# The down matrices of eight expert sets, issued from ScalarE's queue

## What was changed

SyncE no longer issues the down matrices of sets 1 to 9. ScalarE issues them, each set's behind its two copies of the preceding set's down results. For this its loop over the sets is written out, so that the addresses are constants. The transfers go into ScalarE's own DMA queue. The semaphore that they raise is the same. The first set's down matrices and the last set's stay with SyncE.

```diff
@@ block.sync
             for n in range(4, 3 * LAST + 1):
-                sp.wait_ge(unit_used[2 * (n % 3) + 1], n // 3)
-                load_set(n % 3, n // 3)
+                if n % 3 < 2:
+                    sp.wait_ge(unit_used[2 * (n % 3) + 1], n // 3)
+                    load_set(n % 3, n // 3)
@@ block.scalar
-            with act.Fori(0, LAST) as t:
+            for t in range(LAST):
                 silu(t)
                 keep_xg(t + 1)
                 keep_y(t)
+                if t + 1 < LAST:
+                    for j, k in enumerate(members(t + 1)):
+                        act.dma_start(matrix_cols(2, j, 0, 2 * PIECE), wd_d[expert(k), :, :]).then_inc(matrix_full[2], 16)
             silu(LAST)
```

## The computation

```python
y = jnp.zeros_like(xt)
for e in range(N_EXPERTS):          # 32
    he = jax.nn.silu(xt @ w_gate[e]) * (xt @ w_up[e])     # [256,1024] @ [1024,512], twice
    y = y + combine[:, e:e + 1] * (he @ w_down[e])        # [256,512] @ [512,1024]
```

## Baseline

| what | before |
|---|---|
| median of 3 runs (lowest, highest) | 669.02 us (667.63 to 670.67) |
| the profiled execution: its time, its span | 668.21 us, 666.4 us |
| PE busy | 549.7 us (82%) |
| ACT busy | 108.5 us (16%) |
| bytes read from HBM | 221.59 MB |
| chain that ended last | PE 48%, DMA 41%, DVE 6% |
| of it, loads of the down matrices | 39% |
| one load of a down matrix: size, issue to landing | 2048 KB, 27.9 us |
| one load of a gate matrix, of an up matrix | 26.7 us, 27.6 us |

### Its profile

The page is one execution under the profiler, slowest core; times in us unless marked ns, Lnnn a source line. Parts: engine busy times, 40 slices in busy tenths (PEclk is TensorE's granted clock), DMA queues, the critical chain, the costliest instruction groups (busy, mean ns, idle before and its releaser), DMA issues.

```text
span 666.4 us, 10066 instructions
## 1 busy us (share of the span) xinstructions
PE 549.7 (82%) x4300; PEld 279.8 (42%) x4300; DVE 223.0 (33%) x430; ACT 108.5 (16%) x189; POOL 23.3 (3%) x66
## 2 busy tenths in 40 slices
PE   3999999988999999498697778969868588598684
PEld 2888787755447344123132232412414124124131
DVE  7899799877858211001010010100101001001013
ACT  2323631226224110000001000100010000000013
POOL 2043000000010000000000000000000000000000
PEclk9999999999998999888798798989889889798799
DMA  8963030471129899999999999999999999999992
GB/s 333 422 275 147 3 128 12 148 301 81 64 73 375 310 429 426 427 429 430 427 425 426 430 426 429 426 428 429 430 426 427 427 430 427 426 429 427 418 381 99
DMA packets 24204, 223.31 MB, mean 335 GB/s; under 512 B 3424, under 2 KB 3552, under 8 KB 10720
## 3 DMA queue, kind: packets, MB, share of 16 engines
q1 hardware_dynamic: 24160, 222.65, 80.6%
HBM read 221.59 MB, written 1.05 MB: 334 GB/s over the span
## 4 chain that ended last, share of the span: by engine, by line
PE 48%; DMA 41%; DVE 6%; issue 2%; ACT 1%; SPq 1%; DVEq 0%; ACTq 0%
DMA spread<-in_w_down 39%; PE banks L1106 15%; PE banks L679 11%; PE banks L906 4%; PE banks L1110 3%; PE banks L811 2%; PE banks L778 1%; DMA ring<-in_w_in 1%; SPq L462 1%; PE banks L1028 1%; PE banks L1044 1%; PE banks L1151 1%; PE banks L1065 1%; PE banks L1073 1%; PE banks L1052 1%
## 5 line engine op out<-in xcount | busy, mean ns | idle before, releaser
L1106 PE MATMUL banks<-ring,spread 128*32 x1216 | 153.8, 664 | 60.4 <-issue 49.7
L1106 PEld LDWEIGHTS banks<-ring,spread 128*32 128x32 f32 x1216 | 41.3, 120 | 171.7 <-issue 171.7
L1106 PE MATMUL banks<-spread 128*32 (+1 forms) x576 | 74.8, 678 | 25.9 <-DMA spread<-in_w_down 25.2
L1969 DVE TENSOR_TENSOR spread<-col,spread 128x256 f32<-128x256 f32 x22 | 9.3, 421 | 246.2 <-PE banks L1106 219.7
L679 PE MATMUL banks<-xs,ring 128*128 128x256 f32 x320 | 72.0, 382 | 0.0
L679 PEld LDWEIGHTS banks<-xs,ring 128*128 128x128 f32 x320 | 60.1, 190 | 11.0 <-issue 3.2
L1106 PEld LDWEIGHTS banks<-spread 128*32 128x32 f32 x576 | 20.2, 122 | 74.4 <-issue 74.4
L2008 DVE TENSOR_TENSOR spread<-banks,spread 128x512 f32<-128x512 f32 x11 | 11.6, 1057 | 113.0 <-PE banks L1106 103.4
L1073 PE MATMUL banks<-spread,lxp 128*128 128x512 f32 x80 | 37.0, 605 | 0.0
L1417 ACT COPY spread<-banks 128x512 f32<-128x512 f32 x20 | 11.7, 586 | 139.3 <-PE banks L1044 139.3
L1044 PE MATMUL banks<-spread,sml 128*128 128x128 f32 x160 | 31.9, 281 | 0.0
(11 more groups left out here) (406 smaller groups left out, 561.6 us busy)
## 6 DMA issues: line engine op xcount, KB each, us to landing
ring<-in_w_gate SPq DMA_DIRECT2D x29, 2048.0 KB, 26.7
ring<-in_w_up SPq DMA_DIRECT2D x29, 2048.0 KB, 27.6
spread<-in_w_down SPq DMA_DIRECT2D x28, 2048.0 KB, 27.9
ring<-in_w_in SPq DMA_DIRECT2D x11, 1024.0 KB, 18.6
ring<-in_w_gate SPq DMA_DIRECT2D x12, 512.0 KB, 7.3
ring<-in_w_up SPq DMA_DIRECT2D x6, 1024.0 KB, 29.2
spread<-in_w_down SPq DMA_DIRECT2D x5, 1024.0 KB, 20.5
spread<-in_w_out SPq DMA_DIRECT2D x1, 3072.0 KB, 10.7
```

Of the source, the lines that this page charges most:

```text
L1106: m_ = mm(out_bank[rows, :], lhs[:, c, rows], wt, start=c == 0, stop=c == last, tile_position=(0, TILE * k))
L1969: return tt(dst.rearrange("p b (x s) -> p b x s", x=4), iota32.unsqueeze(1).unsqueeze(1).broadcast_to([P, TB, 4, TILE]), rt[:, 128:224].re ...
```

## Expected

The prediction took full DMA engines (428 GB/s) to bound the expert sets; of a 3.5 us standstill at set 5, 1 to 3 us reach the end. Sum: 669.0 + 2.5 = 671.5 us, range 667 to 679 us.

## Timing with the edit

The edit cost 0.93% of the run time.

| kernel | median | lowest to highest | runs | ratio to before, 95% interval |
|---|---|---|---|---|
| before | 669.02 us | 667.21 to 671.39 | 7 | |
| changed | 675.25 us | 673.04 to 677.43 | 7 | 1.0093, 1.0073 to 1.0112 |

The change costs 6.2 us. It moves nine sets, 1 to 9, and not eight as the title has it: ScalarE issues 26 loads, three for each of eight sets and two for set 5. The profiled execution of the changed kernel has a span of 672.8 us (before: 666.4 us).

The account below looks back on a forecast made before the run.

Parts of the forecast that it names:

- The expert stage is bound by the DMA engines, and a second queue can't gain.: Expert sets: DMA share 1.01 at 428 GB/s, TensorE works 33.34 of 45 us; bytes and rate stay.
- ScalarE's issue comes about 1 us later than SyncE's.: Down loads in the expert sets: nearly idle ScalarE issues them about 1 us later than SyncE.
- Two queues get half each.: Expert sets: the down transfer in its own queue was assumed to take half the engines at once.
- The up matrices come as much as 15 us later, the down matrices about as before.: Expert sets: TensorE waits before up products instead of gate and down; down products end some 6 to 12 us later.
- The engines stand still for some 3.5 us at set 5.: Two-expert set 5: gate and up landed by 420, set 4's down products end near 420.5; later arrivals shift 3.5 us.
- Part of the shift is hidden at the end, and 1 to 3 us of it reach the end.: Program end: last gate products again end near 633; only last down matrices come about 3.5 us later, 1 to 3 reaching the end.
- likeliest verdict: Whole kernel: time within 0.5%, chance 0.50, against slower by over 0.5% at 0.42 and faster by over 0.5% at 0.08.

## Review

### Why the prediction was right, and what it sized too small

The main cause of the 6.2 us is a hole in the transfers at the set of two experts. The DMA engines, which otherwise move 428 GB/s through all expert sets, missed 5.7 us of transfers between 415 and 424 us, because everything issued had landed before TensorE had used the down matrices of set 4, the set before it, and so allowed the next load. With the down matrices of set 4 given back to SyncE's queue, and those of the other eight sets still with ScalarE, the hole was gone and the kernel took 669.56 us, 0.9 us over the kernel before. With a hole of 8.5 us made in a single queue, by letting SyncE wait longer before it loaded the pair's down matrices, the kernel before became 8.8 us slower.

- *The expert stage is bound by the DMA engines, and a second queue can't gain.* Right: with both queues active they moved 206 and 220 GB/s side by side, with one 428. Moving the down matrices of sets 5 to 9 alone gave 669.71 us beside 668.25, no gain.
- *ScalarE's issue comes about 1 us later than SyncE's.* It was less: ScalarE issued 0.1 us after the end of the products that freed the place, at 420.69, as its first copy began, and SyncE had been no faster before. The written-out loop alone took 668.9 us beside 668.25.
- *Two queues get half each.* Right where both had work, roughly: 188 and 242 GB/s in one stretch, 206 and 220 in another.
- *The up matrices come as much as 15 us later, the down matrices about as before.* Half right. In sets 6 to 9 TensorE waits about 12 us for the up matrices. In sets 1 to 4 it is the down matrices that are late, with waits of 8.5 to 10.3 us before them and about 2 us before the up products. The up matrices were well under way, with the engines to themselves from 366 to 376 us, before the down load started; the down load then shared with their rest and with the next gate load. Both orders make the down products end later, and that they ended at 420.6, where 420.5 was forecast, is in part luck: the forecast got there by late up matrices, the trace by late down matrices.
- *The engines stand still for some 3.5 us at set 5.* The mechanism was right, the size was off: 5.7 us. The forecast let the loads land by 420 and the engines stand still for 3.5 us from there. In the trace the rate falls from 415 on (393, 213, 82, 33 GB/s), is zero from 419 to 421, and is full again only near 424, though the issue is at 420.69.
- *Part of the shift is hidden at the end, and 1 to 3 us of it reach the end.* This is the step that failed: with 5.7 us of transfers missed the median rose by 6.2 us. TensorE did catch up on the last gate products (they ended at 634.3 us, after 633.3 before), as forecast. Of the last down matrices, which the forecast had at 3.5 us later, it let only a part reach the end and gave them no other cost. TensorE waited 2.46 us for them, and behind that wait the granted clock was 0.74 instead of 1.00, so that 48 products took 7.92 us instead of 5.63. That end is not the hole's alone. With the down matrices of sets 5 to 9 alone moved there was no hole, and still TensorE waited 1.34 us there, its 48 products took 6.96 us, and the kernel took 1.5 us more than before.

The forecast of 671.5 us was 3.7 us short of 675.25, inside its range: of the rise it had 2.5 us where 6.2 were measured. The range, 667 to 679 us, held no change at all too, so to fall in it says little for the mechanism; the hole in the trace says more. Its likeliest verdict, a change within 0.5%, was not what came: it was 0.93% slower.

What stays open is the size of the hole in the executions that have no trace. With the down matrices of sets 1 to 4 alone moved, the traced execution had a hole of 5.4 us and was the slowest of ten, with 675.06 us; the median rose by 3.0 us only (interval 1.8 to 4.2). With the first halves of set 5's down matrices loaded early, the traced execution had no hole and took 669.66 us, but the median was 671.86 us. In that trace the two queues had shared otherwise before the early halves were issued: TensorE waited 3.64 us before set 4's down products, and 9.20 us in the changed kernel. So the hole can differ between executions of one kernel, which would fit both medians; that it does is not shown. The 0.9 us that was left with set 4's load given back has no cause shown either, and its interval includes nothing at all.

### What to carry to other kernels

Where transfers bound a stage, a second queue adds no bandwidth; it only changes the order of arrival, and sharing makes a transfer that was last in line delay those that are needed first. Here it moved 206 and 220 GB/s in two queues where one had moved 428. What has to be kept is the number of bytes outstanding at each issue: look for the place with the smallest load, here the set with two experts instead of three, and ask whether the next buffer comes free before the queues run dry. Read the row of GB/s of the page first: the two low slices, 331 and 382 GB/s in a row of 428, each 16.8 us long, hold 5.6 us of missed transfers, beside 6.2 us of time lost.

### What was not expected of the hardware

A short gap costs more than its idle time. By the packets of the changed kernel's trace no weights were on their way from 418.83 to 421.66, 2.8 us, yet 5.7 us of transfers were missed: the busy share of the 16 engines fell over some 4 us (0.92, 0.50, 0.19, 0.10 in the stretches of 1 us from 415 on), and the restart took about 3 us from the issue at 420.69 to the full rate. In the kernel with the hole in one queue, 6.0 us without weights on their way came with 8.5 us missed.

TensorE's products behind a long wait ran at the lower level of its clock for part of the time: the down products of set 4 took 9.67 us behind a wait of 9.20 us (granted clock 0.50 from 414 to 416, which is 1.2 of 2.4 GHz, and 1.00 from 417 on), and 7.08 us behind one of 2.45 us with set 4's load given back. The next load waits for the end of these products, so by these two durations an estimated 2.6 us of the hole's length come from the slower clock; that was not tried by itself. Against the kernel before, whose same products took 8.36 us, it is 1.3 us. The length of the wait does not settle the duration: in the kernel with the hole in one queue they took 9.68 us behind a wait of 4.22 us, and 8.36 us in the kernel before behind 4.28 us. The Trainium skill's page "TensorE: Matmul & The Clock Gate", section "Part 1: The HAM clock gate", says that an idle array falls to 1.2 GHz and a busy one gets 2.4 GHz; the granted clock in these windows, 0.50 and then 1.00, agrees.
